# Sample attention: the second batch's keys copied by VectorE behind its score copies, the first batch's by ScalarE

## The chip, the cores and the metric

The kernel runs on one core of a Trainium2 chip. The metric is device time in microseconds (us) for one launch, the median of several runs. One profiled execution stands beside it; all rows below are from that one.

## The reference

The program is one inference step of a one-layer decoder trunk that serves two groups with the same weights: a prompt of 1024 tokens and a sample group of 8 batches with 8 new tokens each. Only one part matters here, the sparse attention of the sample group. Each batch has 4096 past tokens in 32 pages of 128, picked through a page table. A page row holds the keys and values for compression, then the keys and values for selected blocks.

```
past_rows = cache_nsa_kv[l][page_table].reshape(Bs, past_len, 4, NSA_KV_HEADS, NSA_HD)
k_cmp = _compress(full[:, :, 0], cmp_pe[0], cmp_w[0])      # 32 tokens -> 1, stride 16
v_cmp = _compress(full[:, :, 1], cmp_pe[1], cmp_w[1])
p_cmp = _masked_probs(q . k_cmp)                           # compressed branch
top_val, top_idx = lax.top_k(importance(p_cmp), 8)         # 8 blocks of 64 tokens
p_sel = _masked_probs(q . k_sel[top_idx])                  # selected branch
o = o_cmp * g0 + o_sel * g1 + o_win * g2                   # + a window branch
```

All data are float32.

## The kernel before

The program is a row of stages with a barrier of all engines between them. The stage in question is `stage_nsa_sample_attend` (tiles named `ns_...`); ahead of it stands the prompt's attention, behind it the trunk (`tr_...`: output projection, cross-attention, MLP).

The stage handles the 8 batches in 4 passes (`bp` 0 to 3) of two batches each (`b2` 0 and 1, here the first and the second batch of a pass). A pass has 8 steps (`s`), numbered through as `g = 8 * bp + s`; a step brings 4 pages of each batch. The pages lie in rings of three slots per batch (`ahead_main`, and `ns_last` for one slot of the second batch). SyncE issues the first batch's page loads, GpSimd the second batch's; both wait, before they refill a slot, for its keys to be copied (`c_kept`), its values to be copied (`v_kept`) and its scores to be done (`sc_done`).

Each engine has one queue, in the order in which its loop is written. Of a step, with before's line numbers:

- TensorE: `scores` (L2601) writes the scores of both batches into one of two banks. After step 3 and after step 7 comes `compress` (L2620), 256 matmuls over the copied keys `cT` (in `ahead_turned`); it waits for `c_kept` of both batches. In steps 3 to 5 it also does the weighted sums of the pass before (`attend`, L2657 to L2678).
- ScalarE: `keep` (L2484) copies the keys and values for compression out of the pages, first batch, then second batch, 128x1024 each (L2494). At step 4 a column is carried over first (L2491). Between these stand the exponentials and every other copy of the turned probabilities (L2522).
- VectorE: `keep_scores` (L2755) copies the score bank into `ssel` (L2758). In passes 1 to 3 there follow, for the pass before: after step 0 maximum and probabilities of the compressed branch; after step 1 the choice of blocks and the first mask over half the scores (L2832); after step 2 the second mask and the maximum; after steps 3 to 5 the other copies of turned probabilities (L2849), and after step 5 the final sums (`finish`, to L2875). After each compress it copies the result out (L2768, L2769).
- GpSimd: loads pages of the second batch (L2456) and copies the selected values of both batches (L2469), 128x512 each.

Of the kernel before, what the change touches and what calls it, by code (L numbers as in the profile page):

```python
# [8 lines left out]
ACT = mybir.ActivationFunctionType  # L9
# [2267 lines left out]
def stage_nsa_sample_attend(nc, io, scr, ident, kbias, vbias, ahead, keys, samples):  # L2277


    NS, R, BP = 8, 3, NB // 2  # L2280
    STEPS = BP * NS
    CARRY = 129
    with Stage(nc, "ns") as st:
# [43 lines left out]
        c_kept = [st.sem(f"c_kept{b2}") for b2 in range(2)]  # L2327
# [47 lines left out]
        def page_ring(b2, g):  # L2375
            return last if (b2, g % R) == (1, 2) else ahead.ring(b2, g % R)

        def pages_of(b2, g):

            if (b2, g) in ahead.MAIN:  # L2380
                return ahead.first_here[b2, g], 64
            return here[b2][g % R], 64 * (g // R + (0 if (b2, g % R) in ahead.MAIN else 1))
# [14 lines left out]
        with nc.Block() as block:  # L2397
# [73 lines left out]
            @block.scalar  # L2471
            def _(act):
                act.dma_start(wab[:, :, :, :, :], io["cmp_wab"]).then_inc(wab_here, 16)
                for dst, name in ((gsum, "gsum"), (bonus, "samp_bonus")):
                    act.dma_start(dst[:, :], io[name]).then_inc(const_here, 16)

                def window(bp):
                    act.wait_ge(kw_done, bp + 1)
                    act.activation(qT[:, bp % 2, :, :].rearrange("p a b -> p (a b)"), mi[:, 0:256], ACT.Copy, scale=HD ** -0.5)
                    if bp:  # L2480
                        act.wait_ge(ns_done, bp)
                    act.activation(knT[:, :, :].rearrange("p a b -> p (a b)"), mi[:, 256:256 + 4 * NT], ACT.Copy).then_inc(q_ready, 1)

                def keep(g):  # L2484
                    bp, s = g // NS, g % NS
                    for b2 in range(2):
                        act.wait_ge(*pages_of(b2, g))
                        if s % 4 == 0 and g:
                            act.wait_ge(cc_done, 2 * bp + s // 4)
                        if s == 4:  # L2490
                            act.activation(cT[:, :, :, b2, 0:1].rearrange("p c e n -> p (c e n)"),  # L2491
                                           cT[:, :, :, b2, CARRY - 1:CARRY].rearrange("p c e n -> p (c e n)"), ACT.Copy)
                        at = 1 + 32 * (s % 4)
                        act.activation(cT[:, :, :, b2, at:at + 32].rearrange("p c e (k n) -> p (c e) k n", k=4),  # L2494
                                       page_ring(b2, g)[:, :, 0:256].rearrange("p k (a n) -> p a k n", n=8), ACT.Copy).then_inc(c_kept[b2], 1)

                def cmp_exp(bp):
                    act.wait_ge(carg_ready, bp + 1)
                    act.activation(pc[:, 0:255], mi[:, 0:255], ACT.Exp, bias=mx[:, 0:1], accum_out=sums[:, bp % 2, 0:1]).then_inc(cexp_done, 1)

                def win_exp(bp):
                    act.wait_ge(warg_ready, bp + 1)
                    act.activation(swin[:, bp % 2, :], swin[:, bp % 2, :], ACT.Exp, bias=mx[:, 2:3], accum_out=sums[:, bp % 2, 2:3]).then_inc(wexp_done, 1)

                def exps(bp, part_range=range(4)):
                    act.wait_ge(arg_ready, bp + 1)
                    for k in part_range:
                        part = ssel[:, third(bp, 2 * k), 1024 * (k % 2):1024 * (k % 2 + 1)]
                        act.activation(part, part, ACT.Exp, bias=mx[:, 1:2], accum_out=parts[:, k:k + 1]).then_inc(exp_done, 1)
                    if 3 not in part_range:  # L2510
                        return
                    part = snew[:, bp % 2, :]
                    act.activation(part, part, ACT.Exp, bias=mx[:, 1:2], accum_out=parts[:, 4:5]).then_inc(exp_done, 1)

                def take(bp, r):
                    act.wait_ge(r_done, bp * NR + r + 1)
                    if r >= 2:
                        act.wait_ge(pv_done, bp * NR + r - 1)
                    if ROUNDS[r][0] == "n":
                        act.activation(pT[0:NT, 1, 0:2 * P], pt[1][0:NT, 0:2 * P], ACT.Copy).then_inc(r_ready[1], 1)  # L2520
                    else:
                        act.activation(pT[:, 1, :], pt[1][:, :], ACT.Copy).then_inc(r_ready[1], 1)  # L2522

                def attend(bp, s):
                    for r in PLAN[s]:
                        if r % 2:
                            take(bp, r)

                window(0)
                for bp in range(BP):  # L2530
                    g = NS * bp
                    for s in range(NS):
                        keep(g + s)
                        if s == 0 and bp:
                            cmp_exp(bp - 1)
                        if s == 1:
                            win_exp(bp)
                        if s == 3 and bp:
                            exps(bp - 1)
                        if s in PLAN and bp:  # L2540
                            attend(bp - 1, s)
                        if s == 6 and bp < BP - 1:
                            window(bp + 1)
                def keep_nat(i):
                    act.wait_ge(nat_turned, i + 1)
                    n = nat_rows(i)
                    act.activation(aT[:, 4:8, i * P:i * P + n], nat_bank(i)[:, :].rearrange("p (k n) -> p k n", k=4)[:, :, 0:n], ACT.Copy).then_inc(nat_kept, 1)

                cmp_exp(BP - 1)
                for i in range(4):  # L2550
                    keep_nat(i)
                exps(BP - 1, range(0, 2))
                take(BP - 1, 1)
                exps(BP - 1, range(2, 4))
                keep_nat(4)
                take(BP - 1, 3)
                keep_nat(5)
                keep_nat(6)
                take(BP - 1, 5)
                keep_nat(7)  # L2560
                keep_nat(8)
                take(BP - 1, 7)
                take(BP - 1, 9)
                store_o(act, BP - 1, range(1, 2))
# [175 lines left out]
            def _(dve):  # L2740
# [13 lines left out]
                def keep_scores(g):  # L2754
                    bp, s = g // NS, g % NS  # L2755
                    item = ITEMS * bp + s + 1
                    dve.wait_ge(sc_done, item + 1)
                    dve.tensor_copy(ssel[:, third(bp, s), 512 * (s % 4):512 * (s % 4 + 1)], sc[item % 2][:, :]).then_inc(sc_kept, 1)  # L2758

                def keep_compressed(bp, h):  # L2760
                    lo = 1 - h
                    at = 127 * h
                    n = 127 + h
                    dve.wait_ge(cc_done, 2 * bp + h + 1)
                    for kv, out in enumerate(cc):
                        d, half = ROWS[kv], ROWS[1 - kv]
                        made = out[:, 0:256].rearrange("p (b n) -> p b n", b=2)[:, :, lo:lo + n]
                        dve.tensor_scalar(kcmp[d, :, at:at + n], made[d], kbias[d, 0:1], None, ALU.add).then_inc(kc_kept, 1)  # L2768
                        dve.tensor_copy(vT[half, :, at:at + n], made[half]).then_inc(vc_kept, 1)  # L2769
# [109 lines left out]
                for bp in range(BP):  # L2879
                    g = NS * bp  # L2880
                    keep_window(bp)
                    for s in range(NS):
                        keep_scores(g + s)
                        if s == 0 and bp:
                            cmp_max(bp - 1)
                            keep_values(bp - 1)
                            cmp_probs(bp - 1)
                        if s == 1 and bp:
                            choose(bp - 1)
                            mask(bp - 1, 0)  # L2890
                        if s == 2 and bp:
                            mask(bp - 1, 1)
                            sel_max(bp - 1)
                        if s == 3:
                            keep_compressed(bp, 0)
                        if s in PLAN and bp:
                            take(bp - 1, s)
                            if s == 5:
                                finish(bp - 1)
                    keep_compressed(bp, 1)  # L2900
# [1443 lines left out]
```

## Time and profile before

| | us |
|---|---|
| runs: median of 3 (lowest, highest) | 2691.38 (2682.26, 2692.33) |
| profiled execution, its time | 2680.3 |
| its span, first to last instruction | 2677.6 |

| stretch of the sample stage | span us | TensorE busy | VectorE busy | ScalarE busy | GpSimd busy |
|---|---|---|---|---|---|
| pass 0, 1078 to 1143 | 65 | 47.27 | 10.59 | 18.07 | 29.92 |
| pass 1, 1143 to 1211 | 68 | 57.71 | 28.16 | 25.40 | 25.70 |
| pass 2, 1211 to 1283 | 72 | 61.38 | 28.33 | 25.31 | 26.85 |
| pass 3, 1283 to 1350 | 67 | 57.85 | 26.67 | 24.80 | 19.31 |

Over the whole span TensorE is busy 93%, VectorE 53%, ScalarE 26% and GpSimd 26%. In the sample stage TensorE is busy less than elsewhere, and no other engine comes near its share. Such sums don't tell who waits for whom; for that one reads the waits and the timeline of each engine side by side. Times in a timeline count from the start of the span.

### The profile page before, as it was taken

How to read it: one execution, taken by the hardware profiler on the slowest of the kernel's cores; microseconds unless marked ns; L12 is line 12 of the kernel's file. 1: busy time of each engine (PE TensorE's matmuls, PEld its weight loads, DVE VectorE, ACT ScalarE, POOL GpSimd, SP SyncE). 2: the span in 40 equal slices, each digit the busy share in tenths (PEclk: the TensorE clock that was granted, in tenths of full speed). 3: DMA queues.
4: the chain of work that ended last, by engine and by line, in shares of the span. 5: the costliest groups of instructions: out<-in, count | busy, mean ns of one | idle time of the engine just before them, and what ended most of it. 6: DMA issues, size and time to landing. Idle time of an engine off the chain costs nothing. (4 is left out here: it accounts for less than half of the span.)

```text
span 2677.6 us, 39466 instructions
## 1 busy us (share of the span) xinstructions
PE 2488.0 (93%) x15136; PEld 1795.8 (67%) x15136; DVE 1429.3 (53%) x2698; ACT 699.5 (26%) x1334; POOL 698.2 (26%) x613
## 2 busy tenths in 40 slices
PE   8999998899888899688889997999999999999999
PEld 5455555788644444355568785787888888888887
DVE  4556654466256664144327343368778777762132
ACT  3434322133244656233321213212101001000000
POOL 0001010122034443443313210215233233311530
PEclk9999998799899999798989999999999999999999
DMA  6011112312522112877653303431111111123344
GB/s 227 26 52 34 45 52 62 141 47 65 155 77 58 24 38 68 296 241 257 225 208 109 113 16 126 158 99 41 48 40 40 48 32 48 46 86 109 137 150 92
DMA packets 205100, 263.56 MB, mean 98 GB/s; under 512 B 58673, under 2 KB 135090, under 8 KB 204530
## 3 DMA queue, kind: packets, MB, share of 16 engines
q1 hardware_dynamic: 182874, 188.97, 22.5%
q0 software_dynamic: 16928, 60.96, 6.4%
q10 hardware_dynamic: 5112, 11.13, 1.3%
q8 instruction: 120, 1.97, 0.3%
q14 instruction: 66, 0.54, 0.1%
HBM read 227.38 MB, written 37.81 MB: 99 GB/s over the span
## 5 line engine op out<-in xcount | busy, mean ns | idle before, releaser
L3605 PE MATMUL tr_bank<-ahead_turned,ahead_main 128*128 128x272 f32 x1056 | 249.2, 392 | 0.0
L3666 PE MATMUL tr_bank<-tr_early,ahead_turned 128*128 128x272 f32 x1056 | 242.3, 392 | 0.0
L3605 PEld LDWEIGHTS tr_bank<-ahead_turned,ahead_main 128*128 128x128 f32 x1056 | 200.6, 190 | 41.4
L3666 PEld LDWEIGHTS tr_bank<-tr_early,ahead_turned 128*128 128x128 f32 x1056 | 200.6, 190 | 41.4
L1119 PE MATMUL front_wide<-front_w_nat,front_x 128*128 128x512 f32 (+1 forms) x576 | 224.2, 546 | 0.0
L1119 PEld LDWEIGHTS front_wide<-front_w_nat,front_x 128*128 128x128 f32 x576 | 109.4, 190 | 107.5 <-issue 95.7
L3351 POOL TENSOR_TENSOR tr_early<-tr_early,tr_small 128x1088 f32<-128x1088 f32 x22 | 54.7, 2487 | 382.0 <-DVEq L4145 382.0
L1103 PE MATMUL front_acc<-front_x,front_w_c 128*128 128x364 f32 (+1 forms) x480 | 150.5, 473 | 0.0
L1956 POOL TENSOR_SCALAR pa_s_win<-pa_s_win,pa_sums 128x640 f32<-128x640 f32 (+4 forms) x64 | 104.1, 1641 | 173.3 <-DVEq L2073 173.3
L1103 PEld LDWEIGHTS front_acc<-front_x,front_w_c 128*128 128x128 f32 x480 | 92.5, 193 | 57.0 <-issue 3.5
L2620 PE MATMUL ns_cc<-ahead_turned,ns_wab 64*64 64x256 f32 x2048 | 121.7, 398 | 3.6 <-issue 3.0
L3812 ACT ACTIVATE tr_early<-tr_bank 128x544 f32<-128x544 f32 x22 | 13.7, 625 | 423.8 <-PE tr_bank L3605 423.1
L3405 PE MATMUL tr_bank<-tr_early 128*128 128x272 f32 x512 | 118.0, 392 | 0.0
L2620 PEld LDWEIGHTS ns_cc<-ahead_turned,ns_wab 64*64 64x64 f32 x2048 | 85.0, 141 | 47.4 <-issue 15.4
L3405 PE MATMUL tr_bank<-ahead_turned,ahead_main 128*128 128x272 f32 x448 | 105.5, 398 | 5.7 <-PEq L71 5.7
L3405 PEld LDWEIGHTS tr_bank<-tr_early 128*128 128x128 f32 x512 | 97.3, 190 | 20.1
L3405 PEld LDWEIGHTS tr_bank<-ahead_turned,ahead_main 128*128 128x128 f32 x448 | 86.2, 193 | 23.8 <-issue 5.9
L77 POOL TENSOR_SCALAR front_rs<-front_hs 128x20 f32<-128x20 f32 x9 | 1.9, 209 | 365.8 <-DVE front_hs L1310 365.8
L3405 PE MATMUL tr_bank<-tr_early,ahead_main 128*128 128x272 f32 x384 | 89.0, 393 | 0.0
L1854 ACT ACTIVATE pa_pT<-pa_tp 128x512 f32<-128x512 f32 x132 | 76.9, 588 | 39.5 <-PE pa_tp L1755 39.5
L3605 PE MATMUL tr_bank<-ahead_main 128*128 128x272 f32 x352 | 84.3, 393 | 0.7 <-issue 0.7
L3605 PE MATMUL tr_bank<-ahead_main,tr_small 128*128 128x272 f32 x352 | 84.4, 393 | 0.2 <-DVEq L3930 0.2
(620 smaller groups left out, 4813.1 us busy)
## 6 DMA issues: line engine op xcount, KB each, us to landing
ahead_main<-in_cache_kv SPq DMA_DIRECT2D x136, 256.0 KB, 4.1
ahead_turned<-in_w_down SPq DMA_DIRECT2D x40, 704.0 KB, 4.5
ahead_main<-in_w_up SPq DMA_DIRECT2D x44, 512.0 KB, 4.8
ahead_main<-in_cache_kv POOLq DMA_DIRECT2D x80, 256.0 KB, 4.7
ns_last<-in_cache_kv POOLq DMA_DIRECT2D x40, 256.0 KB, 4.9
ahead_main<-in_cache_memT POOLq DMA_DIRECT2D x2, 4096.0 KB, 16.1
tr_early<-in_cache_memV POOLq DMA_DIRECT2D x2, 4096.0 KB, 13.7
front_w_c<-in_w_chan SPq DMA_DIRECT2D x12, 512.0 KB, 3.5
```

Of the source, the lines that this page charges most:

```text
L77: pool.tensor_scalar(out, sums, 1.0 / n, EPS, ALU.mult, ALU.add)
L1103: mm = pe.matmul(out[:, g, 0:b - a], w_c[:, c % 2, k, :], x[:, k, a:b], start=(k == 0), stop=(k == KD - 1))
L1119: mm = pe.matmul(wide[:, s, 0:b - a], x[:, k, i * P:(i + 1) * P], w_nat[:, k, a:b], start=(k == 0), stop=(k == KD - 1))
L1854: act.activation(pT[:, t % 3, :], tp[t % 3][:, :], ACT.Copy).then_inc(t_ready, 1)
L1956: m = pool.tensor_scalar(part, part, sums[:, v % 3, x, 1:2], None, ALU.mult)
L2620: m = pe.matmul(out[half, 0:256].rearrange("p (b n) -> p b n", b=2), wab[d, c, e, run, :], cT[d, c, e, :, run:run + 128], start=(n == 0), ...
L3351: pool.tensor_tensor(gT[:, i, :], gT[:, i, :], y0, ALU.mult).then_inc(y_used, 1)
L3405: mm = pe.matmul(out[:, h, :], a[:, k, c * P:(c + 1) * P], b[:, k, cols], start=(k == 0), stop=(k == QT - 1))
L3605: mm = pe.matmul(out[:, h, :], w[:, k, :], b[:, k, cols], start=(k == 0), stop=(k == KD // 2 - 1))
L3666: mm = pe.matmul(out[:, h, :], w[:, f_, :], b[:, f_, cols], start=(f_ == 0), stop=(f_ == FH - 1))
L3812: act.activation(two(p1), bank_of(i, 1), ACT.Copy).then_inc(p1_kept, 1)
```

## The change

`keep` on ScalarE loses its loop over the two batches and keeps the first batch only. A new function `keep_second` on VectorE makes the same copy (and the carried column at step 4) for the second batch, with the same waits on pages and compress, and signals the same semaphore `c_kept[1]`. It is called right behind `keep_scores` of every step.

```diff
                 def keep(g):
                     bp, s = g // NS, g % NS
-                    for b2 in range(2):
-                        act.wait_ge(*pages_of(b2, g))
-                        if s % 4 == 0 and g:
-                            act.wait_ge(cc_done, 2 * bp + s // 4)
...
-                        at = 1 + 32 * (s % 4)
-                        act.activation(cT[:, :, :, b2, at:at + 32].rearrange("p c e (k n) -> p (c e) k n", k=4),
-                                       page_ring(b2, g)[:, :, 0:256].rearrange("p k (a n) -> p a k n", n=8), ACT.Copy).then_inc(c_kept[b2], 1)
+                    act.wait_ge(*pages_of(0, g))
...
+                    at = 1 + 32 * (s % 4)
+                    act.activation(cT[:, :, :, 0, at:at + 32].rearrange("p c e (k n) -> p (c e) k n", k=4),
+                                   page_ring(0, g)[:, :, 0:256].rearrange("p k (a n) -> p a k n", n=8), ACT.Copy).then_inc(c_kept[0], 1)
...
+                def keep_second(g):
+                    bp, s = g // NS, g % NS
+                    dve.wait_ge(*pages_of(1, g))
+                    if s % 4 == 0 and g:
+                        dve.wait_ge(cc_done, 2 * bp + s // 4)
+                    if s == 4:
+                        dve.tensor_copy(cT[:, :, :, 1, 0:1].rearrange("p c e n -> p (c e n)"),
+                                        cT[:, :, :, 1, CARRY - 1:CARRY].rearrange("p c e n -> p (c e n)"))
+                        dve.drain()
+                    at = 1 + 32 * (s % 4)
+                    dve.tensor_copy(cT[:, :, :, 1, at:at + 32].rearrange("p c e (k n) -> p (c e) k n", k=4),
+                                    page_ring(1, g)[:, :, 0:256].rearrange("p k (a n) -> p a k n", n=8)).then_inc(c_kept[1], 1)
...
                         keep_scores(g + s)
+                        keep_second(g + s)
```

Two places of the order show what it moves. The first is VectorE in pass 1, from the first mask (the two `ISA` rows with `ns_ssel`) over steps 2 and 3 to the first compress (`ns_kcmp<-ns_cc`). Before:

```order
L2832 ISA ns_ssel,ns_mx<-ns_ssel,ns_rep 128x2048
L2832 ISA ns_mx 128x1
L2758 COPY ns_ssel<-ns_sc 128x512
L2832 ISA ns_ssel,ns_mx<-ns_ssel,ns_rep 128x2048
L2832 ISA ns_mx 128x1
L2836 TENSOR_REDUCE ns_mx<-ns_snew 128x1
L2838 TENSOR_REDUCE ns_mx<-ns_mx 128x1
L2840 TENSOR_SCALAR ns_mx<-ns_mx 128x1
L2758 COPY ns_ssel<-ns_sc 128x512
L2768 TENSOR_SCALAR ns_kcmp<-ns_cc,kbias 64x2x127
```

The same place in the changed program:

```order
L2844 ISA ns_ssel,ns_mx<-ns_ssel,ns_rep 128x2048
L2844 ISA ns_mx 128x1
L2757 COPY ns_ssel<-ns_sc 128x512
L2769 COPY ahead_turned<-ahead_main 128x32x32
L2844 ISA ns_ssel,ns_mx<-ns_ssel,ns_rep 128x2048
L2844 ISA ns_mx 128x1
L2848 TENSOR_REDUCE ns_mx<-ns_snew 128x1
L2850 TENSOR_REDUCE ns_mx<-ns_mx 128x1
L2852 TENSOR_SCALAR ns_mx<-ns_mx 128x1
L2757 COPY ns_ssel<-ns_sc 128x512
L2769 COPY ahead_turned<-ns_last 128x32x32
L2780 TENSOR_SCALAR ns_kcmp<-ns_cc,kbias 64x2x127
```

The key copies (into `ahead_turned`) of steps 2 and 3 now stand behind the score copies; the one of step 3, which the compress waits for, stands behind both masks.

The second place is VectorE at the end of pass 1, from the last reduction of `finish` to the second compress. Before:

```order
L2866 TENSOR_TENSOR ns_weights<-ns_sums,ns_turn_of 128x4
L2872 TENSOR_TENSOR ns_pT<-ns_ac,ns_weights 128x384
L2875 TENSOR_REDUCE ahead_sample_out<-ns_pT 128x64
L2758 COPY ns_ssel<-ns_sc 128x512 x2
L2768 TENSOR_SCALAR ns_kcmp<-ns_cc,kbias 64x2x128
```

The same place in the changed program:

```order
L2878 TENSOR_TENSOR ns_weights<-ns_sums,ns_turn_of 128x4
L2884 TENSOR_TENSOR ns_pT<-ns_ac,ns_weights 128x384
L2887 TENSOR_REDUCE ahead_sample_out<-ns_pT 128x64
L2757 COPY ns_ssel<-ns_sc 128x512
L2769 COPY ahead_turned<-ns_last 128x32x32
L2757 COPY ns_ssel<-ns_sc 128x512
L2769 COPY ahead_turned<-ahead_main 128x32x32
L2780 TENSOR_SCALAR ns_kcmp<-ns_cc,kbias 64x2x128
```

The two score copies of steps 6 and 7 stood side by side; now a key copy stands behind each.

## Rows read from the trace of the kernel before

**Rows 1.** The first page: the span.
```profile
span 2677.6 us, 39466 instructions
```
**Rows 2.** Chain of waits, first piece in time: start us, us, what.
```profile
1389.42 5.93 PE tr_bank L3405 x16
```
**Rows 3.** Waits in the sample stage: waiting <- waited for, total us, times, longest.
```profile
DVE ns_kcmp L2768 <- PE ns_cc L2620: 108.6, 8, 15.9
...
PE ns_sc L2601 <- DMA ahead_main<-in_cache_kv: 16.3, 6, 3.8
```
**Rows 4.** Timeline, TensorE, pass 1: start us, us, what, count, [idle before <- releaser].
```profile
1154.87 1.09 PE L2601 MATMUL ns_sc<-ahead_main,ns_qT 128*64 128x512 f32 x1 [3.36 <-DMA ahead_main<-in_cache_kv]
...
1156.77 14.64 PE L2620 MATMUL ns_cc<-ahead_turned,ns_wab 64*64 64x256 f32 x256
...
1181.51 1.09 PE L2670 MATMUL ns_ac<-ns_vs,ns_pT 128*64 128x128 f32 x16 [0.80 <-DVE ns_pT L2849]
...
1196.71 14.06 PE L2620 MATMUL ns_cc<-ahead_turned,ns_wab 64*64 64x256 f32 x256 [1.52 <-issue]
```
**Rows 5.** Timeline, ScalarE, pass 1.
```profile
1155.14 1.04 ACT L2494 ACTIVATE ahead_turned<-ns_last 128x1024 f32<-128x1024 f32 x1
...
1194.58 2.03 ACT L2494 ACTIVATE ahead_turned<-ahead_main 128x1024 f32<-128x1024 f32 x2
```
**Rows 6.** Timeline, VectorE, pass 1.
```profile
1150.53 0.42 DVE L2812 COPY ns_pp<-ns_mi 128x255 f32<-128x255 f32 x1 [0.19 <-PE ns_mi L2644]
...
1153.98 2.29 DVE L2832 CUSTOM_DVE_ANT_1 ns_ssel<-ns_ssel,ns_rep 128x2048 f32<-128x2048 f32 x1
...
1156.80 3.16 DVE L2832 CUSTOM_DVE_ANT_1 ns_ssel<-ns_ssel,ns_rep 128x2048 f32<-128x2048 f32 x1
...
1160.42 0.68 DVE L2758 COPY ns_ssel<-ns_sc 128x512 f32<-128x512 f32 x1
...
1180.78 0.68 DVE L2849 COPY ns_pT<-ns_pt 128x512 f32<-128x512 f32 x1
...
1195.14 1.29 DVE L2758 COPY ns_ssel<-ns_sc 128x512 f32<-128x512 f32 x2
```
**Rows 7.** VectorE by line and shape: count | busy us, mean ns | idle before.
```profile
L4141 DVE SCALAR_TENSOR_TENSOR tr_early<-tr_small,ahead_main,tr_early 128x1024 f32<-128x1024 f32 x44 | 56.5, 1284 | 3.3
...
L1255 DVE TENSOR_SCALAR gT<-front_xp,front_conv_w 128x1024 f32<-128x1024 f32 x11 | 8.3, 753 | 1.3
...
L4144 DVE COPY tr_small<-tr_small 128x16 f32<-128x16 f32 x44 | 7.4, 168 | 0.0
```
**Rows 8.** Timeline, GpSimd, pass 1.
```profile
1156.64 1.17 POOL L2469 COPY ns_vs<-ahead_main 128x512 f32<-128x512 f32 x2
```
**Rows 9.** Timeline, TensorE: first compress of passes 2 and 3, second of pass 3.
```profile
1225.98 15.86 PE L2620 MATMUL ns_cc<-ahead_turned,ns_wab 64*64 64x256 f32 x256
...
1297.06 16.15 PE L2620 MATMUL ns_cc<-ahead_turned,ns_wab 64*64 64x256 f32 x256
...
1336.07 14.06 PE L2620 MATMUL ns_cc<-ahead_turned,ns_wab 64*64 64x256 f32 x256
```
**Rows 10.** Timeline, VectorE: score copies ahead of those three compress results.
```profile
1228.56 0.68 DVE L2758 COPY ns_ssel<-ns_sc 128x512 f32<-128x512 f32 x1
...
1300.64 0.68 DVE L2758 COPY ns_ssel<-ns_sc 128x512 f32<-128x512 f32 x1
...
1335.90 1.29 DVE L2758 COPY ns_ssel<-ns_sc 128x512 f32<-128x512 f32 x2
```
**Rows 11.** Timeline, TensorE, pass 0: its two compresses.
```profile
1097.07 15.46 PE L2620 MATMUL ns_cc<-ahead_turned,ns_wab 64*64 64x256 f32 x256 [0.40 <-ACT ahead_turned L2494]
...
1127.16 15.78 PE L2620 MATMUL ns_cc<-ahead_turned,ns_wab 64*64 64x256 f32 x256
```
**Rows 12.** Timeline, VectorE, pass 0: the score copies ahead of them.
```profile
1096.73 0.69 DVE L2758 COPY ns_ssel<-ns_sc 128x512 f32<-128x512 f32 x1 [4.24 <-PE ns_sc L2601]
...
1127.27 0.69 DVE L2758 COPY ns_ssel<-ns_sc 128x512 f32<-128x512 f32 x1 [7.50 <-PE ns_sc L2601]
```

More of the change, by code:

```diff
@@ L2485, in keep @@
                     bp, s = g // NS, g % NS
-                    for b2 in range(2):
-                        act.wait_ge(*pages_of(b2, g))
-                        if s % 4 == 0 and g:
-                            act.wait_ge(cc_done, 2 * bp + s // 4)
-                        if s == 4:
-                            act.activation(cT[:, :, :, b2, 0:1].rearrange("p c e n -> p (c e n)"),
-                                           cT[:, :, :, b2, CARRY - 1:CARRY].rearrange("p c e n -> p (c e n)"), ACT.Copy)
-                        at = 1 + 32 * (s % 4)
-                        act.activation(cT[:, :, :, b2, at:at + 32].rearrange("p c e (k n) -> p (c e) k n", k=4),
-                                       page_ring(b2, g)[:, :, 0:256].rearrange("p k (a n) -> p a k n", n=8), ACT.Copy).then_inc(c_kept[b2], 1)
+                    act.wait_ge(*pages_of(0, g))
+                    if s % 4 == 0 and g:
+                        act.wait_ge(cc_done, 2 * bp + s // 4)
+                    if s == 4:
+                        act.activation(cT[:, :, :, 0, 0:1].rearrange("p c e n -> p (c e n)"),
+                                       cT[:, :, :, 0, CARRY - 1:CARRY].rearrange("p c e n -> p (c e n)"), ACT.Copy)
+                    at = 1 + 32 * (s % 4)
+                    act.activation(cT[:, :, :, 0, at:at + 32].rearrange("p c e (k n) -> p (c e) k n", k=4),
+                                   page_ring(0, g)[:, :, 0:256].rearrange("p k (a n) -> p a k n", n=8), ACT.Copy).then_inc(c_kept[0], 1)
                 def cmp_exp(bp):
@@ L2758, in keep_scores @@
                     dve.tensor_copy(ssel[:, third(bp, s), 512 * (s % 4):512 * (s % 4 + 1)], sc[item % 2][:, :]).then_inc(sc_kept, 1)
+                def keep_second(g):
+                    bp, s = g // NS, g % NS
+                    dve.wait_ge(*pages_of(1, g))
+                    if s % 4 == 0 and g:
+                        dve.wait_ge(cc_done, 2 * bp + s // 4)
+                    if s == 4:
+                        dve.tensor_copy(cT[:, :, :, 1, 0:1].rearrange("p c e n -> p (c e n)"),
[4 more added lines that the diff above has]
+                                    page_ring(1, g)[:, :, 0:256].rearrange("p k (a n) -> p a k n", n=8)).then_inc(c_kept[1], 1)
                 def keep_compressed(bp, h):
```

## The prediction

> **What bounds the kernel now.** I read the first page for the span [rows 1], then the chain of waits, which gives no help here: in order of time it begins at 1389.42, with the trunk's first matmul [rows 2]. The sample stage lies ahead of that (it starts at about 1078), and between the two stands a barrier of all engines, so what the sample stage loses should arrive whole at the end. Inside the stage I went by the waits: VectorE's longest wait is for TensorE's compress matmuls, 108.6 us in 8 times, and TensorE's own largest wait for data is for pages, 16.3 us in 6 times [rows 3]. TensorE is thus the spine of the stage, and a change matters where TensorE is made to wait. The timelines of a pass show where that is. A pass handles two batches in eight steps; after step 3 and after step 7 comes a compress of 256 matmuls, 14.06 to 16.15 us each [rows 4, 9, 11]. A compress waits until the keys of four steps of both batches are copied. In pass 1 ScalarE makes the last copy at 1155.14, as soon as the pages are in, while TensorE still scores [rows 4, 5]; the compress starts at 1156.77 without a wait. VectorE at that moment is far behind: its second mask runs from 1156.80, and its copy of the step-3 scores starts only at 1160.42 [rows 6]. Today nobody waits for that: the next use of those scores lies behind the compress.
>
> **The change, part by part.** ScalarE loses 32 copies of 128x1024, 1.04 us each [rows 5]. VectorE gets the same 32, each behind its score copy of that step, and three carry copies of 128x32. The bytes, the matmuls and the DMA count stay.
>
> *Duration of the new copy.* No row shows a VectorE copy of this shape. From below: an operation of 128x1024 with one input in SBUF takes 753 ns; from above: with two inputs 1284 ns; a copy of 16 elements takes 168 ns [rows 7]. Half rate over the fixed part gives 0.168 + (1.284 - 0.168) / 2 = 0.73 us, close to the 753 ns row, which also has one input; I take 0.73. A score copy of 0.69 us takes two in 1.29 us [rows 6], so an instruction hands over 0.08 us before its end; a score copy moves the queue by 0.61 us, a new copy by 0.65.
>
> *ScalarE's gain.* I cost it at nothing. TensorE waits for ScalarE's key copies only for moments ahead of a compress, and there both batches are needed: the later engine decides. The first batch's copies may end 1.04 us earlier; that frees pages that nobody waits for at that time.
>
> *First compress of passes 1 to 3.* The second batch's copy of step 3 now stands on VectorE behind mask, maximum and score copy. The copies of steps 0, 1 and 2 shift the queue by 3 x 0.65, of which 0.19 falls into an idle time [rows 6]: 1.76. Then 0.61 for the score copy and 0.73 for the key copy, in all 3.10 behind the old start of the score copy. Pass 1: 1160.42 + 3.10 = 1163.52 against 1156.77, 6.75 late [rows 4, 6]. Pass 2: 1228.56 + 3.10 = 1231.66 against 1225.98, 5.68. Pass 3: 1300.64 + 3.10 = 1303.74 against 1297.06, 6.68 [rows 9, 10]. Sum 19.1. The page waits at step 3 (the one that ends at 1154.87 [rows 4]) vanish inside this. The second batch's loads of those pages are released by VectorE's copy of step 0 and so start later, some 3 us by my reckoning; the masks' end at 1160.42 covers 5.5, and only beyond that would it cost anything.
>
> *Step 4, passes 1 to 3.* VectorE's probability copy at 1180.78, directly behind the score copy, ends TensorE's wait of 0.80 at 1181.51 [rows 4, 6]. Key copy and carry copy now stand ahead of it: 0.65 + 0.2 = 0.85 each, 2.55 in all. At step 5 the same order has slack; nothing counted.
>
> *Second compress of passes 1 to 3.* Ahead of it VectorE goes from its last reduction into the score copies of steps 6 and 7 (1195.14), ScalarE into the two key copies from 1194.58 [rows 5, 6]. Now VectorE's queue is 0.61 + 0.65 + 0.61 + 0.73 = 2.60: 1195.14 + 2.60 = 1197.74 against 1196.71, 1.03 late; pass 2 I take as pass 1; pass 3: 1335.90 + 2.60 = 1338.50 against 1336.07, 2.43 [rows 4, 6, 9, 10]. Sum 4.5.
>
> *Pass 0*, which has no masks: score copy and key copy, 1.34, behind 1096.73 and 1127.27, against compress starts at 1097.07 and 1127.16 [rows 11, 12]: 1.00 + 1.45 = 2.45. A page load of pass 0 is also released later, under 1 us; not counted.
>
> Together 19.1 + 2.55 + 4.5 + 2.45 = 28.6 us.
>
> *Two smaller terms.* The second mask of pass 1 took 3.16 us where the first took 2.29 [rows 6]; GpSimd ran its pair of value copies from 1156.64 for 1.17 us just then [rows 8]. With the queue shifted, the two may miss each other: up to 0.87 less in each of three passes; I take half, -1.3. The other term is the length of the compress itself: one that TensorE runs into without a wait took 14.06 us (1336.07), the longest, the first one of pass 3, 16.15 us (1297.06) [rows 9]. With a wait ahead of each, first compresses may grow to 16.15, by 1.5 and 0.3 [rows 4, 9], and second ones by 0 to 2.1; I take +3 in all, between 0 and 8.
>
> Sum: 28.6 - 1.3 + 3.0 = 30.3, so 30 us. Against the profiled execution (2680.3 us, 2.7 around its span) that is 2710; the median of the three runs shown is 11 us above the profiled one, and I put the sum on the median: 2691.4 + 30 = 2721.
>
> *A rule weighed.* The rows show a VectorE operation stretched by 0.87 us while GpSimd copies [rows 6, 8]. The Trainium skill (SBUF — State Buffer, "SBUF: two separate sides") says that VectorE's two-port operations and GpSimd share one pair of ports, held for a whole instruction, the other one fully blocked, while ScalarE's ports are its own. The trace agrees for this mask. By that rule the copies leave the one engine that is never blocked for one that is; what that gives is the port rival below, worked out from the rows.
>
> **The rivals.**
> - *One element per cycle.* The copy's runs of 8 elements may not go at half time; then it takes 1.28, 0.55 more, with 4 copies on the path of each first compress, 1 at step 4 and 2 at each second compress, three passes, and 2 in pass 0: 23 x 0.55 = 12.7. Against it stands the 753 ns row, but that operation reads long runs. 30 + 13 = 43: 2734. Chance 0.12.
> - *Ports held.* If each of these 23 copies met a GpSimd copy pair as the mask did, 23 x 0.87 = 20: 30 + 20 = 50, 2741. Against it: GpSimd's pairs come when pages land, and not one after each score copy. Chance 0.08.
> - *Small loss.* Only the direct wait is paid, the shifts being swallowed by idle time that I take for busy: first compress (0.61 + 0.73) behind the old score copies, 1161.76 - 1156.77 = 4.99, then 3.92 and 4.92, in all 13.8, and nothing else: 2705. Chance 0.06.
> - *Not slower.* The two batches' copies run side by side, and all 8 compresses start up to one ScalarE copy (1.04) earlier: 8.3 us, 2683. It decides at the start of VectorE's step-3 copy: in pass 1 it had to begin before 1156.77 - 0.73 = 1156.04, where VectorE's second mask has not even begun. In pass 0, with no masks, VectorE is idle ahead of the score copy [rows 12], which speaks for it, but there the score itself comes last. Chance 0.04.
>
> **How the numbers follow.** Forecast 0.70, rivals 0.12, 0.08, 0.06, 0.04. The forecast's own lower end is 28.6 less 2.6 (all masks unstretched), with compresses as long as now, 26, on the profiled time 2706; with the small loss the range begins at 2703. With compresses 8 us longer in all and masks stretched as now it is 37, 2728; the two dearer rivals take the range to 2742. A measurement here tells about 0.5% (13.4 us) from no change: forecast and dear rivals lie beyond it, the small loss on its edge. Slower 0.92, same 0.06, faster 0.02.
>
> **What would show it.** In the changed trace each first compress of passes 1 to 3 should be released by VectorE's key copy, not start at the end of the scores, with TensorE idle some 4 to 5 us ahead of it; VectorE's wait for compress should shrink per pass by the time that it now works while TensorE waits. The new copy should read about 0.73 us. The sample stage should be some 30 us longer, the trunk unchanged. I am wrong if the compress starts without a wait for VectorE, or if the difference lies outside the sample stage.

## The result, and the profile after

The changed kernel takes 2724.61 us (median of four runs, 2718.66 to 2731.44) against 2688.6 of the kernel before beside it: 1.0137 [1.011, 1.0164]. The forecast was 2721, slower. The whole interval lies above 1. Runs of one kernel spread over some 17 to 22 us (2675.64 to 2697.43 for before in one set), so beside the times I use a second measure, the length of the sample stage in the trace: from VectorE's first clear of the stage to the trunk's first matmul. A second trace of the kernel before gives 309.41 us where the first gave 311.35, although their spans differ by 8.2; what scatters lies ahead of the stage and behind it.

The first page and the end of the chain, after (this execution took 2727.44 us):

```profile
span 2725.6 us, 39470 instructions
...
PE 2500.6 (92%) x15136; PEld 1809.4 (66%) x15136; DVE 1445.3 (53%) x2734; ACT 668.6 (25%) x1298; POOL 706.3 (26%) x613
...
1433.86 5.98 PE tr_bank L3418 x16
```

The span is 48.0 us longer than in [rows 1]. The stage starts 6.5 us later in this execution (1084.55 against 1078.07) and ends 44.4 later, against [rows 2]. So 38.0 us lie in the stage; the rest lies ahead of it and behind it, where the two traces of before differ as well. The stage as one window, columns: window, length, busy us and instructions of TensorE, its weight loads, VectorE, ScalarE and GpSimd, granted TensorE clock, DMA share, GB/s. First before, then after:

```profile
1078.07:1389.42 311.35, 250.32 (x3109) 157.58 (x3109) 111.02 (x259) 106.33 (x165) 101.78 (x184) 0.90 0.73 248
```
```profile
1084.55:1433.86 349.31, 256.76 (x3108) 167.03 (x3109) 129.97 (x295) 75.18 (x129) 105.16 (x184) 0.85 0.67 221
```

VectorE works 19.0 us more and ScalarE 31.2 less. TensorE works 6.4 us more on the same matmuls and stands idle 92.55 us instead of 61.03, 31.5 more. TensorE's idle time is sorted by line below (count | busy us, mean ns | idle us before it and what ended it), first before, then after:

```profile
L2620 PE MATMUL ns_cc<-ahead_turned,ns_wab 64*64 64x256 f32 x2048 | 121.7, 398 | 3.6 <-issue 3.0 <-ACT ahead_turned L2494 0.4
L2601 PE MATMUL ns_sc<-ahead_main,ns_qT 128*64 128x512 f32 x108 | 41.0, 740 | 26.9 <-DMA ahead_main<-in_cache_kv 16.3 <-DMA ns_last<-in_cache_kv 5.5 <-issue 5.1
L2670 PE MATMUL ns_ac<-ns_vs,ns_pT 128*64 128x128 f32 x512 | 35.9, 284 | 2.4 <-DVE ns_pT L2849 2.4
L2657 PE MATMUL ns_pt<-ident,ns_ssel 128*128 128x128 f32 x128 | 21.4, 291 | 2.5 <-ACT ns_ssel L2509 2.5
...
L2644 PE MATMUL ns_mi<-samples_room 128*128 128x255 f32 x8 | 2.8, 430 | 6.7 <-DVE samples_room L2794 6.7
```
```profile
L2619 PE MATMUL ns_cc<-ahead_turned,ns_wab 64*64 64x256 f32 x2048 | 126.8, 410 | 23.1 <-issue 20.8 <-DVE ahead_turned L2769 2.3
L2600 PE MATMUL ns_sc<-ahead_main,ns_qT 128*64 128x512 f32 x108 | 40.3, 718 | 32.7 <-issue 17.5 <-DMA ahead_main<-in_cache_kv 9.1 <-DMA ns_last<-in_cache_kv 5.3
L2669 PE MATMUL ns_ac<-ns_vs,ns_pT 128*64 128x128 f32 x512 | 36.8, 288 | 5.6 <-DVE ns_pT L2861 5.4
L2656 PE MATMUL ns_pt<-ident,ns_ssel 128*128 128x128 f32 x128 | 22.7, 304 | 4.7 <-ACT ns_ssel L2508 4.7
...
L2643 PE MATMUL ns_mi<-samples_room 128*128 128x255 f32 x8 | 3.3, 501 | 8.4 <-DVE samples_room L2806 8.4
```

Idle time grows by 19.5 us ahead of compress, 5.8 ahead of scores, 3.2 ahead of the weighted sums, 2.2 ahead of the transposed probabilities and 1.7 ahead of the importance, 32.4 in all; all other lines together lose 0.9. Compress itself is 5.1 us of the 6.4 that TensorE works more.

Pass 1 after, as [rows 4, 6] showed it before; VectorE, then TensorE:

```profile
1172.07 3.63 DVE L2844 CUSTOM_DVE_ANT_1 ns_ssel<-ns_ssel,ns_rep 128x2048 f32<-128x2048 f32 x1
...
1176.16 0.68 DVE L2757 COPY ns_ssel<-ns_sc 128x512 f32<-128x512 f32 x1
1176.76 0.68 DVE L2769 COPY ahead_turned<-ns_last 128x1024 f32<-128x1024 f32 x1
```
```profile
1169.41 1.09 PE L2600 MATMUL ns_sc<-ahead_main,ns_qT 128*64 128x512 f32 x1 [4.53 <-issue]
...
1177.55 16.26 PE L2619 MATMUL ns_cc<-ahead_turned,ns_wab 64*64 64x256 f32 x256 [6.16 <-issue]
```

The profile puts the 6.16 us down to "issue", yet compress starts 0.11 us behind VectorE's key copy (1177.44): a wait for several semaphores, the last of which is that copy. The page wait has not vanished: the scores of step 3 still stood 4.53 us. The load that fills that slot was issued 1.22 us behind the end of VectorE's step-0 copy (1160.81), though the profile names the scores, which had ended at about 1157.7:

```profile
1160.13 0.68 DVE L2769 COPY ahead_turned<-ns_last 128x1024 f32<-128x1024 f32 x1
```
```profile
1162.03 0.54 POOL L2456 DMA_DIRECT2D ns_last<-in_cache_kv  x1 [10.80 <-PE ns_sc L2600]
```

That page wait costs nothing of its own here: those scores end at 1171.38, and VectorE begins its second mask, which stands ahead of their copy, only at 1172.07.

### The profile page after: what moved, and what is told of

The parts are those of the page before. It is cut to its first block and busy times, and to the rows that moved or that the text cites. A ratio compares the mean times of both kernels' runs of the same rounds, so it can differ in the third digit from the quotient of the medians.

```text
span 2725.6 us, 39470 instructions
## 1 busy us (share of the span) xinstructions
PE 2500.6 (92%) x15136; PEld 1809.4 (66%) x15136; DVE 1445.3 (53%) x2734; ACT 668.6 (25%) x1298; POOL 706.3 (26%) x613
## 5 line engine op out<-in xcount | busy, mean ns | idle before, releaser
L2619 PE MATMUL ns_cc<-ahead_turned,ns_wab 64*64 64x256 f32 x2048 | 126.8, 410 | 23.1 <-issue 20.8
L2619 PEld LDWEIGHTS ns_cc<-ahead_turned,ns_wab 64*64 64x64 f32 x2048 | 93.0, 146 | 64.3 <-issue 34.7
L3825 ACT ACTIVATE tr_early<-tr_bank 128x544 f32<-128x544 f32 x22 | 13.7, 624 | 423.8 <-PE tr_bank L3618 423.1
## 6 DMA issues: line engine op xcount, KB each, us to landing
tr_early<-in_cache_memV POOLq DMA_DIRECT2D x2, 4096.0 KB, 13.7
```

The source lines that it names most:

```text
L2619: m = pe.matmul(out[half, 0:256].rearrange("p (b n) -> p b n", b=2), wab[d, c, e, run, :], cT[d, c, e, :, run:run + 128], start=(n == 0), ...
L3825: act.activation(two(p1), bank_of(i, 1), ACT.Copy).then_inc(p1_kept, 1)
```

## The experiments

Theory Q: the loss is the place in VectorE's queue that compress now waits for. Theory P: it is the copies themselves, their time and their contention with GpSimd. "Stage" is the stage's length less 310.4, the mean of the two traces of before.

| run | ratio [95%] | stage us |
|---|---|---|
| the change | 1.0137 [1.011, 1.0164] | +38.9 |
| e1 wait only | 1.0068 [1.0047, 1.0089] | +18.1 |
| e2 step 3 back | 1.0085 [1.0066, 1.0105] | +21.6 |
| e3 step 3 earlier | 1.0117 [1.0096, 1.0137] | +32.1 |
| e4 steps 0, 3, 4, 7 back | 1.0048 [1.003, 1.0067] | +12.3 |
| e5 score copies twice | 1.0025 [1.001, 1.0041] | +1.7 |
| e6 wait and twice | 1.0144 [1.0121, 1.0168] | +39.3 |
| e7, e10 steps 1, 2 only | 1.0059 [1.0038, 1.0079]; 1.0027 [1.0013, 1.0042] | +7.4; +6.0 |
| e8 ScalarE step 7 first | 0.9998 [0.9982, 1.0014] | -1.8 |
| e9 step 1 only | 1.0003 [0.999, 1.0017] | -1.7 |

The two measures are not the same thing: a stage is one trace, a ratio many runs. By its ratio e5 is 6.7 us slower (2.7 to 11.0) where its one stage says 1.7, and e7 is 16 us slower where its stage says 7.4.

**e1, the wait without the copies.** All key copies stay on ScalarE; compress (TensorE) also waits for VectorE's score copy of its last step, the place behind which the change puts the key copy.

```
                     for b2 in range(2):
                         pe.wait_ge(c_kept[b2], g)
+                    pe.wait_ge(sc_kept, ITEMS * bp + 4 * h + 5)
```

> The kernel before, with ScalarE still making all key copies; the only edit is that each compress also waits for VectorE's score copy of its last step. Theory Q (the loss is the wait of the compress for VectorE's place in its queue, behind the masks): first compresses start at the end of the old score copies, 1161.03 - 1156.77 = 4.3, 3.2 and 4.2 us later in passes 1 to 3, plus 0.3 + 0.8 in pass 0 and 1.1 at the last second compress: +14 us, up to +17 if the compresses themselves take longer. Rival P (the loss comes from the 32 copies themselves, their time on VectorE and the ports shared with GpSimd): no copy is added, so 0.

The stage is 18.1 us longer, nearly half of the change's loss with no work moved. In pass 1 VectorE's score copy of step 3 comes behind its second mask, and compress follows it:

```profile
1165.79 0.68 DVE L2759 COPY ns_ssel<-ns_sc 128x512 f32<-128x512 f32 x1
```
```profile
1166.68 15.63 PE L2621 MATMUL ns_cc<-ahead_turned,ns_wab 64*64 64x256 f32 x256 [4.97 <-issue]
```

That is a little above what Q expected (+14, up to +17); P has nothing for it.

**e2, e3, e4: parts of the change undone or moved.** In e2 and e4 (and e7, e9, e10 below) the tuple `ON_DVE` says which steps of the second batch VectorE copies (the last two lines are in its loop); ScalarE copies the others (the first two lines), and each reader counts both.

```
-                    for b2 in range(2):
+                    for b2 in range(1 if s in ON_DVE else 2):
...
+                        if s in ON_DVE:
+                            keep_second(g + s)
```

> The changed kernel with the second batch's copy of step 3 (all four passes) back on ScalarE, the other 28 on VectorE. Theory Q: the first compress follows the end of the step-3 scores again; read from the trace after, 6.0, 3.0 and 4.8 us less in passes 1 to 3 and 2.1 less in pass 0, 16 of the 36 us: +20 against the kernel before. What is left then is the later page loads of step 3, step 4 and the second compress. Rival P: 28 of 32 copies stay, so 36 x 28/32 = +31.

> The changed kernel with the second batch's copies of steps 0, 3, 4 and 7 on ScalarE, those of steps 1, 2, 5 and 6 (16 of 32) on VectorE. Theory Q: those four are the ones that a compress, a page load that TensorE waits for, or the probability copy of step 4 stands behind; without them -2 to +4 us against the kernel before. Rival P: half the copies stay, so half the loss, +18.

In e3 VectorE makes the copy of step 3 ahead of the second mask:

```
-                        keep_second(g + s)
+                        if s != 3 or bp == 0:
+                            keep_second(g + s)
+                        if s == 2 and bp:
+                            keep_second(g + 3)
```

> The changed kernel, all 32 copies still on VectorE, but in passes 1 to 3 the copy of step 3 stands right behind that of step 2, ahead of the second mask. Theory Q: the compress then waits for the pages and one copy only: 4.7, 3.0 and 3.4 us less than in the changed kernel, 11 in all, so +25 against the kernel before. Rival P: all copies stay, so +36 as in the changed kernel.

e2 is where Q put it. e3 lies between the two, nearer to P's +36 than to Q's +25. First compresses of passes 1 to 3 came 8.5 us earlier than in the change, not 11: in passes 1 and 2 the copy that compress waits for met a pair of GpSimd's copies and took 2.03 and 2.04 us instead of 0.68. So contention does cost where a reader waits right behind the copy; here it is 2.7 us. In pass 1:

```profile
1162.88 2.03 DVE L2769 COPY ahead_turned<-ns_last 128x1024 f32<-128x1024 f32 x1
```

e4 lies between too: Q had expected next to nothing. Its trace shows two waits that I had overlooked. Compress needs all four steps. In passes 1 to 3 the first compress stood 2.46, 0.83 and 2.76 us and started 0.2 us behind VectorE's step-2 copy, which stands behind the first mask; pass 1:

```profile
1156.70 16.55 PE L2630 MATMUL ns_cc<-ahead_turned,ns_wab 64*64 64x256 f32 x256 [2.46 <-issue]
```

In pass 3 VectorE's copy of step 6 stands behind the final sums, and the second compress follows it:

```profile
1343.87 0.68 DVE L2780 COPY ahead_turned<-ahead_main 128x1024 f32<-128x1024 f32 x1
```
```profile
1344.77 1.53 PE L2630 MATMUL ns_cc<-ahead_turned,ns_wab 64*64 64x256 f32 x24 [1.26 <-issue]
```

These waits are 7.3 of e4's 12.3 us; the rest stays open. So neither theory was complete. The next two runs take wait and work apart.

**e5 and e6, the work without the copies.** ScalarE keeps all key copies. VectorE makes each of its 32 score copies twice, which reads PSUM (the memory that TensorE writes) and not the pages; in e6 compress waits for the second of these as in e1.

```
                     dve.tensor_copy(ssel[...], sc[item % 2][:, :])
+                    dve.drain()
+                    dve.tensor_copy(ssel[...], sc[item % 2][:, :]).then_inc(sc_kept, 1)
```

> Before, with VectorE making each of its 32 score copies of the first half of the pass loop a second time (128x512, 0.69 us, with a drain between the two), and ScalarE still making all key copies: VectorE gets about the same added time at the same places, but no compress waits for it, and no copy reads or writes what GpSimd's copies could share. Theory Q (the loss is the place in VectorE's queue that the compress waits for): +2 to +7 us, by masks, choose and pT copies that come 0.7 to 1.4 us later. Rival T (VectorE's added time by itself is the loss): +15 to +21 us, the rest of the change after the wait alone (39 less 18). Rival P (what remains beside the wait is contention of the copies with GpSimd's): 0 to +3.

> The same doubled score copies, and the compress waits for VectorE's second score copy of its last step, as in the change it waits for the key copy there; all key copies are on ScalarE. Theory Q: position and added time together are the change, so +33 to +41 us, nearly all of the change's 39, with first compresses of passes 1 to 3 late by 5 to 9 us each. Rival P (the key copies' contention with GpSimd carries a good part): +20 to +27, the wait alone (18) and little more.

The stages as windows, e5, then e6:

```profile
1086.96:1399.09 312.13, 248.22 (x3109) 159.85 (x3109) 130.69 (x291) 105.83 (x165) 104.63 (x184) 0.90 0.73 248
```
```profile
1081.78:1431.44 349.66, 257.44 (x3108) 164.64 (x3109) 132.02 (x291) 106.00 (x165) 106.11 (x184) 0.86 0.66 221
```

VectorE's busy time in e5 is 130.69 us, as in the changed kernel (129.97), and the stage is 1.7 us longer. With the wait added, e6, TensorE stands idle 92.2 us (349.66 - 257.44), as in the changed kernel (92.55). Wait alone +18.1, work alone +1.7 (or +6.7 by the runs), both +39.3: the two don't add; the same work costs far more where compress waits behind it. Rival T of e5 (+15 to +21) falls with that. Between Q and P e5 does not decide, since a stage of +1.7 fits both; e6 does, at +39.3 where P had +20 to +27. No key copy is on VectorE in e6, so a loss of this size needs none. That is not the same as no contention in the change: e6 spreads its idle time otherwise,

```profile
L2621 PE MATMUL ns_cc<-ahead_turned,ns_wab 64*64 64x256 f32 x2048 | 127.6, 412 | 34.2 <-issue 32.4 <-DVE ns_ssel L2761 1.9
L2601 PE MATMUL ns_sc<-ahead_main,ns_qT 128*64 128x512 f32 x108 | 41.7, 743 | 17.9 <-issue 7.7 <-DMA ahead_main<-in_cache_kv 4.5 <-DMA ns_last<-in_cache_kv 4.0
```

34.2 us ahead of compress and 17.9 ahead of scores, where the change has 23.1 and 32.7. In e6 ScalarE still copies the keys, so the pages come free early and scores wait less for them; the sums agree (52.1 and 55.8), the parts do not.

**e7, e9, e10: which copy is waited for.**

> The change for steps 1 and 2 of each pass alone; steps 0, 3, 4, 5, 6 and 7 of the second batch are ScalarE's again, so no compress has a late VectorE copy ahead of it. Theory Q: the wait of the second compress of pass 3 for VectorE's step-6 copy, found in the run with steps 1, 2, 5 and 6, goes (1.26 us), and so does the stretched step-5 copy ahead of a pT copy: +2 to +7 us, what the two copies push the masks back by. Rival P (every key copy on VectorE costs its own contention): half of that run's 10 to 13 or more, +6 to +10.

The time of e7 lay above both ranges; its stage (+7.4) lay just above Q's range and inside P's, so e7 does not decide between them. The trace shows that the expectation was wrong in its premise: step 2's copy stands behind the first mask, and compress started 0.2 us behind it, as it had in e4.

```profile
1162.90 1.05 DVE L2780 COPY ahead_turned<-ahead_main 128x1024 f32<-128x1024 f32 x1
```
```profile
1164.16 16.62 PE L2630 MATMUL ns_cc<-ahead_turned,ns_wab 64*64 64x256 f32 x256 [2.58 <-issue]
```

> Steps 1 and 2 once more: its stage was only 6.4 us longer than in the kernel before in the trace, but the median of its times 16.7 us longer. If the trace showed a short one of its runs, the time is again +10 to +20 and the second trace's stage is longer than the first's by several us; if the median was chance, +3 to +9.

The second set of runs of the same kernel gave less than half the loss of the first (6.9 us after 16.7), and a stage of 316.36 after 317.75. I take 6 to 7 us, the stages' figure; why the first median lay higher isn't known.

> The change for step 1 of each pass alone. In the run with steps 1 and 2 the first compress of passes 1 to 3 still waited 2.58, 1.01 and 1.74 us, and started 0.2 us behind VectorE's step-2 copy (1162.90, 1.05 us, behind the first mask; compress 1164.16): step 2's place was not as free as was thought. Step 1's copy stands ahead of choose and is long done when compress starts. Theory Q: those waits go, so -1 to +4 us against before, although step 1's copy itself takes 1.75 to 2.05 us there beside GpSimd's two copies and pushes the masks back by as much. Rival P (the stretched copy is the loss): its 1.1 to 1.4 us of stretch and 0.7 of its own in three passes, +5 to +8.

With step 1 alone nothing is lost, although that copy is the most contended of all (1.75 us in pass 1, 2.05 in pass 3): VectorE's copy, then GpSimd's pair, then compress without a wait.

```profile
1149.77 1.75 DVE L2780 COPY ahead_turned<-ahead_main 128x1024 f32<-128x1024 f32 x1
```
```profile
1149.79 1.17 POOL L2479 COPY ns_vs<-ahead_main 128x512 f32<-128x512 f32 x2
```
```profile
1155.15 15.34 PE L2630 MATMUL ns_cc<-ahead_turned,ns_wab 64*64 64x256 f32 x256
```

This decides for Q: a stretched copy that nobody waits for is free within the scatter, while one of 0.68 us behind a mask, as at step 3 of the change, is not.

**e8, a try at a faster kernel.** ScalarE makes its step-7 pair ahead of the next pass's query copies.

```
-                        keep(g + s)
+                        if s < 7:
+                            keep(g + s)
...
+                        if s == 6:
+                            keep(g + 7)
                         if s == 6 and bp < BP - 1:
                             window(bp + 1)
```

> The kernel before, with ScalarE making the step-7 key copies of a pass ahead of the next pass's query copies instead of behind them. Both theories agree here; it is a try at a faster kernel. In the kernel before, ScalarE's step-7 pair ends at 1196.61 in pass 1 and the second compress starts at 1196.71 after 1.52 us idle, and again 1.51 us in pass 2. If that copy is what the compress waits for, the idle goes: -2 to -4 us (2683). If the page of step 7 lands late anyway, 0.

The two idle times of 1.5 us ahead of second compresses are gone (that of pass 1 was in [rows 4]), the stage is 1.8 us shorter, no more than a stage scatters, and the total shows no difference: the 2 to 4 us expected are not shown. **e11, the kernel before once more,** gave the second stage length:

> The kernel before, for a second trace. Both theories: the sample stage (VectorE's first clear to the first transposition behind it) takes 311.35 us again. If stages differ by chance from run to run, up to 315, with the difference in the last segment (53.35 us from the last compress on in the first trace, 53.9 to 55.2 in all others).

The stage came out 1.9 us shorter, with 51.97 us from the last compress on, so a stage is good to some 2 us. No version here beats the kernel before.

## Why the prediction was right, step by step

The mechanism, place and sign were right; the stage lost 38 us where the sum said 30. That 2721 lies within 4 us of 2724.61 is in part luck: the sum stood on a median of 2691.4, the kernel before beside the change came out at 2688.6, and the medians are 35.9 apart. Idle times alone don't tell what a wait cost, since a wait in one place can end one in another. So I compare starts of compresses, whose stretches add up to the stage (us; forecast without its +3 for longer compresses):

| stretch | before | after | more | forecast |
|---|---|---|---|---|
| start of the stage to pass 0's first compress | 19.0 | 20.8 | 1.8 | 1.0 |
| from there to pass 0's second | 30.1 | 33.6 | 3.5 | 1.45 |
| a second compress to the next pass's first, three times | 88.8 | 109.3 | 20.4 | 19.1 - 1.3 |
| first to second compress, passes 1 to 3 | 120.1 | 130.4 | 10.3 | 2.55 + 4.5 |
| last compress to the trunk | 53.4 | 55.2 | 1.9 | 0 |

- **First compresses of passes 1 to 3.** Of the 20.4 us, 1.0 is pass 0's longer second compress; 19.4 remain where the forecast had 19.1, less 1.3 for the masks. Idle time ahead of them is 6.16, 3.03 and 4.86 us (forecast: some 4 to 5 each). The importance wait (+1.7) lies in here: step 0's key copy stands ahead of the compressed branch's maximum, so its probabilities come 0.6 us later in each pass.
- **Second compresses.** Of the 10.3 us from first to second compresses, 3.0 are longer first compresses, 3.0 step 4, 2.6 this term and 1.7 slower matmuls in pass 3. Forecast 4.5. Pass 3 came as priced (2.35 us of idle time, forecast 2.43). Passes 1 and 2 were to add 1.03 each and added next to nothing: compress waited 1.49 us in both, 1.52 and 1.51 before. VectorE was through its final sums early enough to start step 6's key copy before the last scores ended (1218.71), and step 7's ended 0.1 us ahead of compress:

```profile
1218.22 0.68 DVE L2769 COPY ahead_turned<-ns_last 128x1024 f32<-128x1024 f32 x1
...
1219.42 0.68 DVE L2769 COPY ahead_turned<-ahead_main 128x1024 f32<-128x1024 f32 x1
```
```profile
1220.20 14.06 PE L2619 MATMUL ns_cc<-ahead_turned,ns_wab 64*64 64x256 f32 x256 [1.49 <-issue]
```

- **The copy.** Forecast 0.73 us, found 0.68, so not one element per cycle: that rival falls. Of the 22 copies out of the first ring (ns, least, median, most) one was stretched by 0.5 us beside GpSimd's pair and one by 0.2, and none of the other 30 key copies by more than 0.03; the ports-held rival, which wanted 0.87 from each of 23, falls too.

```profile
L2769 DVE COPY ahead_turned<-ahead_main x22: 677/683/1197, 1090.8 to 1377.8; 128x1024 f32<-128x1024 f32 x22
```

- **Step 4.** Forecast 2.55. The wait rose from 0.8 to 1.80 us in each of the three passes, 3.0 in all. In pass 3 the matmuls behind it then ran 1.7 us slower (11.2 us from 1361.75 to 1372.95, 9.5 before), in part at 1.2 GHz: the granted clock of the second line's stretch, in the columns of the stage windows, is 0.70. The same wait in passes 1 and 2 was not followed by this.

```profile
1361.75 1.09 PE L2669 MATMUL ns_ac<-ns_vs,ns_pT 128*64 128x128 f32 x16 [1.80 <-DVE ns_pT L2861]
```
```profile
1361.70:1367.40 5.70, 5.65 (x56) 4.57 (x58) 0.69 (x1) 0.60 (x1) 3.26 (x7) 0.70 0.85 262
```

- **Pass 0.** 1.8 us instead of 1.0 ahead of the first compress, where the stretched copy of 1.20 us stands. Of the 3.5 behind it, 1.1 is the first compress's own length and 1.43 the wait for VectorE's key copy (forecast 1.45). The remaining 1.0 is the page load that the forecast named, "under 1 us; not counted": its size was about right, and leaving it out of the sum was not. VectorE copies the keys of step 4 only behind the results of the first compress and the score copy; GpSimd's next load of a ring slot waits for it, and TensorE's scores of step 7 wait for a page. VectorE, GpSimd, TensorE:

```profile
1124.72 0.69 DVE L2769 COPY ahead_turned<-ahead_main 128x1024 f32<-128x1024 f32 x1
```
```profile
1126.63 0.54 POOL L2456 DMA_DIRECT2D ahead_main<-in_cache_kv  x1 [9.17 <-DVE ahead_turned L2769]
```
```profile
1135.55 1.98 PE L2600 MATMUL ns_sc<-ahead_main,ns_qT 128*64 128x512 f32 x4 [9.20 <-issue]
```

The 9.20 us look like a large loss, but TensorE waited there before as well (2.66 and 5.08 us): from the end of the first compress to the scores of step 7 it takes 13.7 us, 12.7 before.

- **Masks and GpSimd.** The masks' own term came out as forecast (-1.3), though not for the reason given. The second masks of passes 2 and 3 fell to 2.28 us, from 3.19 and 3.21; they did not miss GpSimd's pair, but this time the pair was held up (a line of it stands in the last section). That of pass 1 grew from 3.16 [rows 6] to 3.63. Left out was the choice of blocks: before, its first operation met the pair in each pass, for 1.1 us in all; now a later one did, as here (0.97 us before):

```profile
1165.08 2.21 DVE L2830 TENSOR_TENSOR ns_imp<-ns_imp,ns_pp 128x64 f32<-128x64 f32 x3
```
```profile
1165.99 1.17 POOL L2469 COPY ns_vs<-ahead_main 128x512 f32<-128x512 f32 x2
```

Masks -0.91 - 0.93 + 0.47 = -1.4, choice 1.24 + 1.19 + 1.24 - 1.1 = +2.6: together +1.2, where the forecast had -1.3.

- **Longer compresses**, forecast +3, found +5.1 (126.8 us for all eight; 121.7 and 121.3 in the two traces of before). First ones of passes 1 to 3 grew by 1.62, 1.09 and 0.28, and pass 0's two by 1.08 and 1.01, which the forecast had left out. The granted clock goes with it. The first compress of pass 1 before, then after, in the columns of the stage windows:

```profile
1156.77:1171.41 14.64, 14.64 (x259) 9.46 (x258) 4.18 (x7) 4.92 (x10) 6.50 (x12) 0.96 0.92 315
```
```profile
1177.55:1193.81 16.26, 16.26 (x257) 11.37 (x258) 0.00 (x0) 3.66 (x8) 3.94 (x8) 0.86 0.79 264
```

The forecast's reason, a wait right ahead of compress, is not shown. In e11, the kernel before once more, the same compress took 16.12 us without a wait; in the change pass 3's second one took 14.06 behind 2.35 us of idle time. So the sum of eight may be read, but not the growth of a single one. First e11, then the change:

```profile
1164.18 16.12 PE L2620 MATMUL ns_cc<-ahead_turned,ns_wab 64*64 64x256 f32 x256
```
```profile
1378.62 14.06 PE L2619 MATMUL ns_cc<-ahead_turned,ns_wab 64*64 64x256 f32 x256 [2.35 <-issue]
```

- **Behind the last compress.** The wait of the transposed probabilities (+2.2) lies here, behind the last key copy. It is 3.2 us in e1 and 3.7 in e5, which move no key copy, and 2.5 and 1.7 in the two traces of before; the stretch itself is 53.35 and 51.97 us in those two. The 1.9 us are not shown to be the change's.
- **A sign that failed.** VectorE's wait for compress was to shrink. It grew, from 108.6 us [rows 3] to 128.4. This follows from the forecast's own mechanism: compress now starts when VectorE's last copy is done, so VectorE has nothing left to do while compress runs.

```profile
DVE ns_kcmp L2780 <- PE ns_cc L2619: 128.4, 8, 17.1
```

The small-loss rival (13.8) is not far from e1's 18.1, where compress waits and nothing is moved; the change costs twice that. "Not slower" falls with the first compress of pass 1. From the trunk's first matmul to the end of the span it takes 1291.7 us, 1288.2 and 1290.6 in the two traces of before.

## What to carry to other kernels

Before work is moved to an engine with spare time, ask what stands ahead of it in that engine's queue when its reader becomes ready. Copies on an engine that is 53% busy cost little where nobody waited for them (stage -1.7 us in e9, +1.7 in e5, whose runs say 2.7 to 11.0). Where the reader inherited the queue ahead of them, it was several times their length: in e6 a copy of 0.69 us goes with first compresses that stood 7.10 to 8.01 us. When a reader waits for several steps, follow each step's place, not only the last one's: e4 and e7 both missed step 2's, e4 step 6's as well.

## What the runs showed of the hardware

VectorE's operations and GpSimd's copies held each other up, in both directions. A key copy that met a GpSimd pair took up to 2.05 us (e9, pass 3) instead of 0.68, with the pair at its usual 1.17; elsewhere, as here in pass 2 of the change, the pair took 2.64 while a mask ran at its usual length:

```profile
1250.53 2.28 DVE L2844 CUSTOM_DVE_ANT_1 ns_ssel<-ns_ssel,ns_rep 128x2048 f32<-128x2048 f32 x1
```
```profile
1251.20 2.64 POOL L2469 COPY ns_vs<-ahead_main 128x512 f32<-128x512 f32 x2
```

The recorded starts don't always tell who yields: the mask of 3.63 us began at 1172.07, GpSimd's pair at 1172.38, and the mask was the one that stretched. By the Trainium skill (SBUF — State Buffer, "SBUF: two separate sides") whichever of the two starts first holds the shared ports for the whole instruction. The stretch of the mask, 1.35 us or more than the pair's whole 1.17, agrees with that; the recorded starts of this mask read the other way round, and no run here shows which of the two really began first.

The same 256 matmuls of a compress took 14.06 us at a granted clock of 1.00, all of it at 2.4 GHz, and 16.26 at 0.86, part of it at 1.2 GHz. What makes the clock fall is not shown here: of the second compresses of the change, those of passes 1 and 2 both stood 1.49 us before they began, and took 14.06 and 15.74 us.
